# The narrow weight strip in a place of its own and loaded third, and two residual chunks loaded at the last head pair

### Which function is being tuned?

```python
u = _rmsnorm(x, lw['g_attn'])
zA, zq, zk, zv, ziq, zik, ziw, zmq, zg = _split(u @ lw['w_in'], IN_SIZES)
o_a, new_shift, new_wkv = _rwkv7_time_mix(zA, shift0, wkv0, lw)
...
o_b = _dsa_attention(...)            # indexer scores, top-k, attention with a relative bias
o_m = _memory_attention(zmq.reshape(B, T, H_M, HD_M), mem_k, mem_v)
gates = jax.nn.sigmoid(zg).reshape(B, T, N_BRANCH, D_MODEL)
mixed = (gates[:, :, 0] * (o_a @ lw['p_a']) + gates[:, :, 1] * (o_b @ lw['p_b'])
         + gates[:, :, 2] * (o_m @ lw['p_m']))
h = x + mixed @ lw['w_o']
h = h + _hier_moe(_rmsnorm(h, lw['g_ffn']), lw)   # top group of 4, top 2 of its 4 experts
```

### What does the change do?

The narrow strip gets a place of its own (`narrow`) and is loaded behind strip 2, before strip 3, on the semaphore `side_in`. The ring no longer holds it, so every later strip moves up by one, and the slot that each strip of the ring takes is shifted by one, as are the buffers cut from the ring. The first two residual chunks are issued by ScalarE's queue when the last head pair is done (`oa_done`), ahead of the barrier, in place of behind it.

```diff
+        narrow = cut(SC, 4096, KC, P)
...
-        R_A = 24
+        R_A = 23
...
                 if n < R_PAIR:
-                    return produced(2 * n + 1)
+                    return produced(2 * n + (1 if n < 4 else 3))
...
-                if n == 4:
-                    v = kview(w_in)
-                    return lambda sl: [(rslot[sl][:, :, 0:96], v[:, :, C_IK:C_IK + 96]),
-                                       (rslot[sl][:, :, 96:128], v[:, :, 13 * STRIP:A_COLS])]
-                if n < 7:
-                    return halves(w_in, C_Q + 1024 + (n - 5) * STRIP)
+                if n < 6:
+                    return halves(w_in, C_Q + 1024 + (n - 4) * STRIP)
...
             load(XM, a["mem_prompt"][0].rearrange("(t p) d -> p t d", p=P), "mem_in")
-            for n in range(2, 23):
+            strip(2, front(2))
+            load(narrow[:, :, 0:96], kview(w_in)[:, :, C_IK:C_IK + 96], "side_in")
+            load(narrow[:, :, 96:128], kview(w_in)[:, :, 13 * STRIP:A_COLS], "side_in")
+            for n in range(3, 22):
                 strip(n, front(n))
...
-                q, t = (u // 2) % RING, u % 2
+                r, t = u // 2 - (u >= U_PLAIN), u % 2
+                wv = narrow if u == U_PLAIN - 2 else rslot[r % RING]
                 if k == 0:
-                    if t == 0:
-                        pe.wait_ge(*slot_full(u // 2))
+                    if u == U_PLAIN - 2:
+                        pe.wait_ge(s("side_in"), 32)
+                    elif t == 0:
+                        pe.wait_ge(*slot_full(r))
...
+            act.wait_ge(s("oa_done"), PAIRS)
+            x_chunk(0)
+            x_chunk(1)
             phase_end(act, 1)
             phase_wait(act, 1)
             act.wait_ge(s("out_wkv"), 32 * PAIRS)
...
-            x_chunk(0)
-            x_chunk(1)
```

More of the change, by code:

```diff
@@ L260, in build @@
         MS = (cut(SC, 4608, 4096), cut(Z_t, 8192, 4096), cut(Z_t, 0, 4096), cut(Z_t, 4096, 4096),
-              *(cut(ring[s], 0, 4096) for s in (2, 0, 1)), cut(FORM_t, 0, 4096), cut(SC, 0, 4096))
+              *(cut(ring[s], 0, 4096) for s in (1, 2, 0)), cut(FORM_t, 0, 4096), cut(SC, 0, 4096))
         NSLOT = len(MS)
@@ L311, in build @@
         sel = cut(SC, 11328, 3, P)
-        gB = (CON[:, K_M2:K_M2 + 512], Z_t[:, 15424:15936], ring[1][:, 0:1024])
-        gB2 = ring[1][:, 1024:1536]
+        gB = (CON[:, K_M2:K_M2 + 512], Z_t[:, 15424:15936], ring[0][:, 0:1024])
+        gB2 = ring[0][:, 1024:1536]
         u2T = cut(Z_t, 0, KC, T)
@@ L475, in front @@
                     return halves(w_in, C_Q + 1536 + n * STRIP)
-                if n == 4:
-                    v = kview(w_in)
-                    return lambda sl: [(rslot[sl][:, :, 0:96], v[:, :, C_IK:C_IK + 96]),
-                                       (rslot[sl][:, :, 96:128], v[:, :, 13 * STRIP:A_COLS])]
-                if n < 7:
-                    return halves(w_in, C_Q + 1024 + (n - 5) * STRIP)
[L482 to L488, removed]
+                if n < 6:
+                    return halves(w_in, C_Q + 1024 + (n - 4) * STRIP)
+                if n < 10:
+                    return halves(w_in, C_Q + (n - 6) * STRIP)
+                if n < 18:
+                    return halves(a["w_mem_kv"][0], (n - 10) * STRIP)
+                if n < 22:
+                    return halves(w_in, C_MQ + (n - 18) * STRIP)
+                if n == 22:
                     return halves(w_in, 12 * STRIP)
@@ L502, in _ @@
                              mkv[:, :, D_A * n:D_A * (n + 1)]).then_inc(s("out_mem"), 16)
-            for n in range(23, 26):
+            for n in range(22, 25):
                 strip(n, front(n))
             sp.wait_ge(s("at_out"), len(TOK) * H_B)
-            load(mks[:, :, :], a["cache_mem_k"][0, 0].rearrange("(t p) h d -> p t (h d)", p=P), "mks_in")
+            load(mks[:, :, :], a["cache_mem_k"][0, 0].rearrange("(t p) h d -> p t (h d)", p=P), "side_in")
             sp.wait_ge(s("out_kv"), 96)
             load(mvs[:, :, :], a["cache_mem_v"][0, 0].rearrange("(t p) h d -> p t (h d)", p=P), "mvs_in")
-            for n in range(26, R_PAIR):
+            for n in range(25, R_PAIR):
                 strip(n, front(n))
@@ L808, in unit @@
                     if is_mem(u):
-                        ins = mm(bank[t][:, 0:STRIP], muT[:, c, P * t:P * t + P], rslot[q][:, c, :], start=c == 0, stop=c == KC - 1)
+                        ins = mm(bank[t][:, 0:STRIP], muT[:, c, P * t:P * t + P], wv[:, c, :], start=c == 0, stop=c == KC - 1)
                     else:
                         b = bank[7 if u == U_PLAIN - 2 else t]
-                        ins = mm(b[:, 0:T], rslot[q][:, c, P * t:P * t + P], uT[:, c, :], start=c == 0, stop=c == KC - 1)
+                        ins = mm(b[:, 0:T], wv[:, c, P * t:P * t + P], uT[:, c, :], start=c == 0, stop=c == KC - 1)
                 if k == 3:
@@ L933, in _ @@
                     fill(4)
-                    pe.wait_ge(s("mks_in"), 16)
+                    pe.wait_ge(s("side_in"), 48)
                 elif n and n % 4 == 0:
@@ L1625, in _ @@
                 gate(9)
-            phase_end(act, 1)
-            phase_wait(act, 1)
-            act.wait_ge(s("out_wkv"), 32 * PAIRS)
             def x_chunk(g):
@@ L1634, in x_chunk @@
                 act.dma_start(XRC[g % 2][0:TS, 2, :], a["x_sample"][0][:, cs]).then_inc(xr_in[g], 16)
+            act.wait_ge(s("oa_done"), PAIRS)
             x_chunk(0)
             x_chunk(1)
+            phase_end(act, 1)
+            phase_wait(act, 1)
+            act.wait_ge(s("out_wkv"), 32 * PAIRS)
             def token_squares(final, n):
```

### Where does the old version spend its time?

How to read it: one execution, slowest core, us unless ns; L and a number is a source line. 1 busy time by engine, 2 the same in 40 slices (tenths; PEclk the granted TensorE clock), 3 DMA queues, 4 the chain that set the end, 5 groups by cost and what they waited for, 6 DMA issues and landing times.

```text
span 2104.9 us, 27544 instructions
## 1 busy us (share of the span) xinstructions
PE 2003.6 (95%) x11565; PEld 1367.2 (65%) x11565; DVE 631.6 (30%) x1689; ACT 262.0 (12%) x643; POOL 138.5 (7%) x151
## 2 busy tenths in 40 slices
PE   8879999999999999999999999997995999898997
PEld 6647788877777777777777777776884333333332
DVE  2035122212221443534435345332113221121112
ACT  2222111121110110100101101000111000000002
POOL 0010000000000000000000000012552000000000
PEclk9989999999999999999999999998997999999999
DMA  8563433442344231522424313355434999999997
GB/s 279 88 178 120 133 120 120 160 160 81 102 135 126 85 124 42 164 86 81 124 79 128 124 43 122 122 215 204 145 125 197 406 427 427 428 427 427 428 422 280
DMA packets 196703, 404.51 MB, mean 192 GB/s; under 512 B 11648, under 2 KB 166112, under 8 KB 181472
## 3 DMA queue, kind: packets, MB, share of 16 engines
q1 hardware_dynamic: 187616, 379.50, 49.5%
q0 software_dynamic: 6304, 19.14, 3.4%
q10 hardware_dynamic: 2656, 4.06, 0.6%
HBM read 392.01 MB, written 10.67 MB: 191 GB/s over the span
## 4 chain that ended last, share of the span: by engine, by line
PE 86%; DMA 11%; DVE 1%; issue 1%; SPq 1%; DVEq 0%; ACT 0%; ACTq 0%
PE bank L1018 19%; PE bank L812 19%; PE bank L1020 6%; PE bank L1169 6%; PE bank L1278 5%; PE bank L809 5%; PE bank L1311 3%; DMA Z<-in_w 3%; PE bank L1128 3%; DMA SC<-in_w 3%; PE bank L1328 2%; DMA ring<-in_w 2%; DMA ring<-in_w_in 2%; PE bank L1261 2%; PE bank L1063 1%; PE bank L1069 1%
## 5 line engine op out<-in xcount | busy, mean ns | idle before, releaser
L812 PE MATMUL bank<-uT,ring 128*128 128x288 f32 x1728 | 440.2, 411 | 20.0 <-DMA ring<-in_w_in 19.5
L1018 PE MATMUL bank<-uT,ring 128*128 128x288 f32 x1536 | 406.4, 414 | 0.0
L812 PEld LDWEIGHTS bank<-uT,ring 128*128 128x128 f32 x1728 | 325.7, 192 | 111.4 <-DMA ring<-in_w_in 19.9
L1018 PEld LDWEIGHTS bank<-uT,ring 128*128 128x128 f32 x1536 | 282.8, 190 | 78.8 <-issue 3.1
L1020 PE MATMUL bank<-Z,ring 128*128 128x288 f32 x512 | 140.5, 418 | 0.0
L809 PE MATMUL bank<-ring,Z 128*128 128x256 f32 x512 | 117.4, 383 | 0.0
L1020 PEld LDWEIGHTS bank<-Z,ring 128*128 128x128 f32 x512 | 92.7, 190 | 25.6 <-issue 1.4
L809 PEld LDWEIGHTS bank<-ring,Z 128*128 128x128 f32 x512 | 95.5, 190 | 16.1 <-issue 2.3
L1278 PE MATMUL bank<-ring,Z 128*64 128x512 f32 x256 | 91.5, 623 | 8.2 <-issue 8.2
L1278 PE MATMUL bank<-Z 128*64 128x512 f32 x256 | 88.7, 612 | 4.3 <-issue 4.3
L1603 ACT ACTIVATE Z<-bank 128x288 f32<-128x288 f32 x48 | 19.7, 410 | 584.0 <-PE bank L1018 584.0
(11 more groups left out here) (435 smaller groups left out, 2175.8 us busy)
## 6 DMA issues: line engine op xcount, KB each, us to landing
ring<-in_w_in SPq DMA_DIRECT2D x102, 1024.0 KB, 7.7
Z<-in_w SPq DMA_DIRECT2D x31, 2048.0 KB, 30.3
ring<-in_w SPq DMA_DIRECT2D x30, 2048.0 KB, 30.4
SC<-in_w SPq DMA_DIRECT2D x21, 2048.0 KB, 29.1
FORM<-in_w SPq DMA_DIRECT2D x10, 2048.0 KB, 34.0
ring<-in_w_mem_kv SPq DMA_DIRECT2D x16, 1024.0 KB, 6.6
ring<-in_w_o SPq DMA_DIRECT2D x16, 1024.0 KB, 6.6
ring<-in_p_b SPq DMA_DIRECT2D x8, 1024.0 KB, 10.5
```

Source lines behind the costliest of these rows:

```text
L812: ins = mm(b[:, 0:T], rslot[q][:, c, P * t:P * t + P], uT[:, c, :], start=c == 0, stop=c == KC - 1)
L1018: ins = mm(b[:, 0:T], wv[:, c, P * t:P * t + P], uT[:, c, :], start=c == 0, stop=c == last - 1)
```

### How fast was the old version?

| what | value |
|---|---|
| median time of three runs | 2101.35 us |
| the profiled execution: its time, its span | 2106.75 us, 2104.9 us |
| TensorE matmul busy | 2003.6 us (95%) |
| VectorE, ScalarE, GpSimd busy | 631.6, 262.0, 138.5 us |
| DMA moved | 404.51 MB, mean 192 GB/s; 422 to 428 GB/s in eight of the last nine of 40 slices |
| chain that ended last | TensorE 86%, DMA 11%, VectorE 1% |
| strip after the narrow one | issued at 74.65 us, first used at 118.73 us |
| relative-bias rows to DRAM | 2560 KB, 54.1 us from issue to landing |
| DMA from 84 to 111 us | software queue 1.36 MB in 265 packets, sync queue 0.22 MB in 212 packets |
| `p_a` products end, first `w_o` product starts | 1436.9 us, 1439.48 us |

### What happened to the run time?

The edit saved 1.3% of the run time.

The changed kernel takes 2073.39 us (median of four runs, 2073.08 to 2074.17), against 2101.01 us for the kernel before, timed beside it in four runs (2098.90 to 2104.97). The ratio is 0.9867 with a 95% interval of 0.985 to 0.9884. That is a gain of 27.6 us. In two later comparisons the kernel before was slower by some 4 us, and over all its 20 runs the median is 2104.55 us (2098.90 to 2107.78); the changed kernel was timed in the first comparison only, and against 2104.55 us its gain would be 31 us. Bytes moved and instructions are the same in both.

A forecast was written before the change was run, and what follows sets the result against it. The prediction took TensorE's stream to bound the kernel at both places: 2101.35 - 19.6 (strip) - 12.3 (residual chunks) + 1 (lost later) = about 2070.5 us. It predicted 2071 us, range 2065 to 2086 us.

The forecast's parts named there:

- The cause of the gain: Two TensorE waits on transfers go: 19.5 us for the strip behind the narrow one, 10.8 us for residual chunks behind the barrier.
- The bias write holds the strip: Strip behind the narrow one, issued at 74.65 us into the 54.1 us bias write, keeps TensorE waiting 19.5 us.
- The head start: That strip takes the narrow one's issue time, 55.65 us, 2.4 us ahead of the bias write's issue.
- The landing, mis-sized: Three quarters of the strip move before about 61 us, some 30 packets per held engine follow; landed near 93, needed at 99.
- The next strip, 2 us given back: Strip issued at 74.65 us as before lands near 119 us, needed near 117 us, so 2 us come back.
- The clock: Lower clock behind both waits cost 2.6 us at the first and 2.9 us at the second; 2.1 and 2 us counted.
- The residual chunks: Behind the barrier, chunks issued some 60 us earlier have landed: 10.8 + 2 - 0.5 = about 12.3 us gained.
- GpSimd's sums: GpSimd's weight sums at the residual chunks, 2.35 us each, keep pace, with perhaps 0.5 us of waiting.
- What follows keeps the lead: Later work, expert weights too, is released by TensorE's progress, so both gains reach the end, less about 1 us.

### Why was the prediction right?

The forecast was 2071 us (2065 to 2086); 2073.4 us were measured. Its main steps, one by one:

**The cause of the gain.** Two waits of TensorE on transfers are gone, 19.5 us for the weight strip behind the narrow one and 10.8 us for the first residual chunk, and most of the lower clock behind each. The spans fell by 33.6 us, of which 1.7 us are a dip of the clock that comes and goes from one execution to the next. The medians fell by 27.6 us side by side, and by 31 us against the median of all 20 runs of the kernel before, 2104.55 us. With the narrow strip's part alone the kernel took 2085.7 us, with the residual chunks' part alone 2091.4 us, against 2105.45 us before: 19.8 and 14.1 us, which together are near the 33.6 us of the spans.

**The bias write holds the strip.** This reading was right and was the core of the case. With the bias write cut to an eighth in the kernel before, the strip issued at the same late time landed in 13.0 us in place of 44.5, the wait vanished, and the time fell by 23.8 us. The traces show how. The strip's two loads raise one semaphore by 16 each, in single steps, and TensorE needs all 32. Times of the steps, in us:

| kernel | strip first issued | step 8 | step 16 | step 24 | step 32 |
|---|---|---|---|---|---|
| before | 74.24 | 79.09 | 84.05 | 114.80 | 118.69 |
| after | 55.84 | 60.92 | 61.23 | 65.62 | 74.12 |
| before, bias write cut to an eighth | 74.08 | 82.34 | 84.36 | 85.26 | 87.05 |
| after, narrow strip loaded at its old time | 56.62 | 64.79 | 68.42 | 113.05 | 115.93 |

The bias write's own 16 steps come in two groups as well: in the kernel before, eight by 63.3 us and eight from 111.7 to 112.2 us. Together with its share below, this says that it occupies eight of the 16 DMA engines, and half of either load of the strip is stuck on these. The software queue's row and the sync queue's row, of the kernel before from 84 to 111 us:

```profile
q1 hardware_dynamic: 212, 0.22, 2.3%
q0 software_dynamic: 265, 1.36, 47.5%
```

The bias write takes 47.5% of the time of all 16 engines at 1.36 MB in 27 us. One of its packets holds 5 KB and takes 0.77 us; one of the strip's holds 1 KB and takes 0.05 us. From 84.1 to 89 us no packet of the strip moves at all; from 89 to 110 us they pass one by one between the larger ones, 204 against 208. So a queue that ran at over 300 GB/s on the narrow strip gets 8. By the Trainium skill, page "DMA: Bandwidth & Descriptors", section "Why a DMA increments its semaphore by 16 and not by 1", a transfer is spread over the largest number of engines, up to 16, that divides the slowest dimension of both its sides. The slowest one here is the eight heads, and the trace agrees with a share of about a half and with the two groups of eight steps. The Trainium skill's section "Queues, rings and completion order" of the same page says that each engine takes turns between its queues by packets. The near equality of 204 and 208 fits that; the 5 us without a packet of the strip stay open.

The sync engine is held up too. In the kernel before it needs 19.4 us to issue the first load of the next strip, where 0.4 us were enough with the bias write cut down. The timeline of the sync engine in the kernel before, from 90 to 100 us:

```profile
91.51 19.41 SPq L465 DMA_DIRECT2D ring<-in_w_in  x1
```

**The head start.** The strip's first load is issued at 55.84 us in place of 74.24 us (its second at 74.65 us), 2.4 us ahead of the bias write's issue. With the narrow strip loaded at its old time, right ahead of this strip, the kernel took 2091.4 us, 18.0 us more, and TensorE waited 17.9 us for it. It was then no faster than with the residual chunks' part alone, 2091.4 us as well. So the order decides, not the slot that came free.

**The landing, mis-sized.** The forecast let three quarters of the strip move by about 61 us, then 30 packets on each held-up engine at one per us, and put the landing at 93 us, 6 us ahead of the need. It came at 74.12 us. The sync queue of the kernel after, from 56 to 61.3 us and then from 61.3 to 70 us:

```profile
q1 hardware_dynamic: 1355, 1.37, 84.3%
```

```profile
q1 hardware_dynamic: 706, 0.71, 24.9%
```

By 61 us only 60% of the strip's 2048 packets had moved (1237), less than forecast. But the bias write was in no one's way yet: its first data packet started at 62.6 us, 4.4 us after its issue (2.5 us in the kernel before), and its first packets took 0.2 us each. At 64 us, when they had reached 0.77 us, 90 packets of the strip were left, about 11 on each of eight engines. These took until 74.1 us, about one per us. So the rate of the forecast held; the term that was mis-sized is the remainder, 11 packets on an engine in place of 30. The need at 99.3 us would have been met either way.

**The next strip, 2 us given back: wrong in kind, near in size.** Forecast to land near 119 us and to be needed at 117 us, it landed at 119.61 us, but it held nobody: TensorE finished with the strip before it only at 124.9 us, within the filling of 40 matmuls that starts at 122.64 us. What gave time back was another consumer of the bias write, which the forecast overlooked: VectorE waits for it (`brow_out`) ahead of the sums of the indexer's scores. VectorE in the kernel after:

```profile
104.16 0.32 DVE L1834 TENSOR_SCALAR VEC<-SC 128x16 f32<-128x16 f32 x3
113.56 0.30 DVE L1848 MEMSET SC<- 32x288 f32 x1 [9.09 <-DMA bias_rows<-NK]
```

Before the change VectorE came to this point at 127.02 us, when the write had landed. With TensorE 22.3 us earlier, the write's landing at 113.4 us became the limit, and 3.1 us of the lead were lost, of which 2.3 us stand as a wait. With the bias write cut down in the changed kernel that wait was gone, and the time was 2069.1 us, some 4 us lower. The sums write no buffer that the bias write reads; what shares its place is the top-k's penalty buffer, `pen`, written behind them. Moving the wait down to there was not tried. That 2 us were forecast and 3.1 us lost, for another reason, is luck in the sum.

**The clock.** The forecast took 2.1 of 2.6 us at the first place and 2 of 2.9 us at the second; 2.8 us came at the first. At the second the stage gained 12.57 us, of which 10.77 us were the wait, so 1.8 us net came from the clock: 3.2 us gained, and 1.4 us lost to 3 us at 0.58 behind the barrier's 2.6 us pause. The kernel before had this pause without the dip, and so had the run with the residual chunks' part alone, so those 1.4 us are not the change's.

**The residual chunks.** 12.3 us forecast, 12.6 us in the traces of before and after, 14.0 us with the chunks' part alone, whose trace has no dip there. GpSimd's sums cost TensorE no wait at all, where 0.5 us had been allowed. The forecast held back 1.4 us, for these sums and on the clock, and the dip took as much; that they agree is luck.

**What follows keeps the lead.** The lead is 33.45 us at the third residual transpose and 33.6 us at the end, though the experts' weights stream near 427 GB/s. Their loads are released by TensorE's progress, so they moved with it. The 1 us taken off for this did not occur.

### What carries over to other kernels?

A wait on a weight load can be a queueing problem: look at what else uses the DMA engines between its issue and its landing, and put a prefetch a few us ahead of a long slow transfer, since behind it, or just 0.3 us ahead, the same load took 44 to 59 us, and with 2.4 us of lead 18 us, with all but a twentieth of it moved in 8 us. When such a wait is removed, list everyone else who waits for the slow transfer, since the next of them sets the new limit. Loads that do not depend on a barrier belong ahead of it, where their target buffers are free; what such a move was worth here could be read from the wait plus the lower clock behind it.

### What did the runs show of the hardware that was not expected?

- A write of 2.5 MB with the eight heads as its outer dimension took 54.1 us, about 48 GB/s, and kept eight of the 16 DMA engines busy (share 0.475). Half of the semaphore steps of a 2 MB strip issued beside it came within 10 us, the last after 44 us.
- On the held engines a 1 KB packet of the strip (0.05 us) passed behind each 5 KB packet of the write (0.77 us). Eight engines at 0.82 us for such a pair would pass 205 pairs in 21 us; 204 and 208 packets were counted.
- The write's first data packet came 2.5 us after its issue in the kernel before and 4.4 us in the kernel after, and its first packets there took 0.2 us: 0.71 MB of the sync queue got through between 61.3 and 70 us, against 0.22 MB from 84 to 111 us.
- The spread of the times differs between kernels: 8.9 us over 20 runs of the kernel before, 9.1 us over six runs of the one that waited 17.9 us behind the bias write, 5.0 us over four runs with the narrow strip's part alone, 1.1 us over four of the changed kernel. It does not follow the waits for transfers: with the chunks' part alone, which waits 18.7 us for the strip, it was 2.9 us over four runs, and with the bias write cut down in the kernel before, which waits 10.4 us for the residual, 1.0 us over four. Why stays open.
- The clock fell to half near 560 us for 3.4 us in the traces of the kernel before and of the narrow strip's part alone, and for 13.7 us with the narrow strip at its old time; in the other four traces it stayed full at that place. TensorE paused 1.0 us ahead of that place in all seven. The first product behind the barrier likewise ran at 1.00 in some traces and at 0.58 in that of the changed kernel. What decides it stays open.
